# Finer inputs, early shares of the latent keys, one sum of squares under the key factors, and second values placed one at a time

### What is the reference?

```python
proj = rmsnorm(x) @ w_in                      # c_q 256, c_kv 128, k_idx 64, w_idx 8
c_q, c_kv, k_idx = rmsnorm(c_q), rmsnorm(c_kv), rmsnorm(k_idx)
q_idx = (c_q @ w_qidx).reshape(S, 8, 64)
q_lat = einsum('shd,chd->shc', (c_q @ w_uq).reshape(S, 16, 64), w_uk)
score = einsum('qh,qhs->qs', w_idx, relu(einsum('qhd,sd->qhs', q_idx, k_idx)))
idx = top_k(where(causal, score, -inf), 128)  # per query
logits = q_lat @ c_kv[idx].T + rel_bias[bucket(q - idx)]
o = softmax(logits) @ c_kv[idx] @ w_uv        # 16 heads
x = x + o @ w_o
x = x + square(relu(rmsnorm(x) @ w_up)) @ w_down
```

### What does the change do?

It has these parts.

- The inputs come in eight DMAs, a feature tile each. The smaller inputs are issued in another order: `caus` and `x` move ahead, `w_uq` behind them.
- For the first three tiles (`EARLY_KEYS`) TensorE makes the latent keys' shares with the tile, four products each, into four banks; the remaining five tiles' products stay behind the scores (`rest_of_latent_keys`). `ckv_mm` is counted per key block.
- The squares are scaled so that VectorE can add `ssum` and `ksq` into one tile, `both`, and TensorE needs four products of one column ahead of the fifth score, not eight. Four products that sum `ssum` alone move behind the factors, with the queries' sum.
- The factors are written by GpSimd in one instruction, the last product of the Newton step spread over 96 columns per block, and TensorE transposes them (four transposes). The diagonal matrices are gone. The factors now stand behind the first key block and ahead of the bias product.
- The scores go round three banks, not four. The squares of the queries are taken ahead of the ReLUs.
- The causal mask is added in the first head's weighted add; L628 goes. The logits are kept negated, so that VectorE's reduction gives the negated maximum at once; L645 goes. The inverse sums are a reciprocal of two columns and a copy that spreads it, not a reciprocal of 128 columns.
- The second values are placed one product at a time, behind the transposes of heads 1, 2, 3 and 4, and VectorE takes them at its heads 4, 5, 6 and 7. VectorE scales a pair's output two heads later than before.

The diff, cut to its core (left out: tile and semaphore declarations, banks, signs):

```diff
-MASKED, NOT_YET, TAKEN = -1e30, -3e38, -3.4e38
+MASKED, NOT_YET, TAKEN = -1e30, -1e30, -3.4e38
...
-X_PARTS = ((0, 1), (1, 2), (2, 4), (4, 6), (6, 7), (7, 8))
+X_PARTS = tuple((k, k + 1) for k in range(KT))
...
-SCORE_BANKS, LATENT_BANKS = (6, 7, 0, 1), (1, 0, 4, 3)
+SCORE_BANKS, LATENT_BANKS = (0, 1, 2), (0, 1, 2, 3)
+EARLY_KEYS = 3
...
+ODD_VALUES = (4, 5, 6, 7)
...
-    sp.dma_start(wuq[:, :, :], w_uq).then_inc(wuq_in, 16)
+    sp.dma_start(caus, causal).then_inc(caus_in, 16)
     sp.dma_start(relb, rel_bias).then_inc(rel_in, 16)
     sp.dma_start(onehot, buckets).then_inc(rel_in, 16)
+    sp.dma_start(x[:, :], own_x).then_inc(xo_in, 16)
+    sp.dma_start(wuq[:, :, :], w_uq).then_inc(wuq_in, 16)
     sp.dma_start(vec[:, :], vectors).then_inc(vec_in, 16)
-    sp.dma_start(caus, causal).then_inc(caus_in, 16)
-    sp.dma_start(x[:, :], own_x).then_inc(xo_in, 16)
     sp.dma_start(wuk[:, :, :], w_uk).then_inc(wu_in, 16)
     sp.dma_start(wuv, w_uv).then_inc(wu_in, 16)
...
-    pool.wait_ge(ksum_rdy, 2)
-    pool.tensor_scalar(v4, ss5[:, 0:4], EPS, EPS * EPS, ALU.mult, ALU.add).then_inc(step4, 1)
-    pool.wait_ge(step4, 1)
-    pool.tensor_tensor(v4, v4, ksum, ALU.add).then_inc(step4, 1)
...
-    pool.wait_ge(r4_rdy, 1)
-    for b in range(KB):
-        pool.tensor_scalar(rdiag[:, b, :], ident[:, :], r4[:, b:b + 1], None, ALU.mult).then_inc(rdiag_rdy, 1)
...
+    pool.wait_ge(ksum_rdy, 1)
+    inverse_root(v4, y4, t4, [step4, 0])
+    pool.tensor_tensor(factors, y4.unsqueeze(2).to_broadcast([P, KB, ROWS]), t4.unsqueeze(2).to_broadcast([P, KB, ROWS]),
+                       ALU.mult).then_inc(factors_rdy, 1)
+    pool.wait_ge(stat_rdy, 2)
+    pool.tensor_scalar(v5, ss5, EPS * EPS, None, ALU.add).then_inc(step5, 1)
+    pool.wait_ge(stat_rdy, KB + 3)
...
-        act.activation(sqk[:, k % 2, :], xkT[:, k, :], ACT.Square, scale=D ** -0.5).then_inc(sqk_rdy, 1)
...
+    act.wait_ge(qi0_rdy, 1)
+    for n in range(2):
+        act.activation(cqsq[:, ROWS * n:ROWS * n + ROWS], newest_first(ps[:, 2 + n, 0:ROWS]), ACT.Square,
+                       scale=D_CQ ** -0.5).then_inc(cqsq_rdy, 1)
...
-            act.activation(ss5[:, 0:4], ps[:, 2, 208:212], ACT.Copy).then_inc(ksum_rdy, 1)
-            act.activation(ksum, ps[:, 2, 212:216], ACT.Copy).then_inc(ksum_rdy, 1)
+            act.activation(v4, ps[:, 3, 408:412], ACT.Copy).then_inc(ksum_rdy, 1)
...
-    for n in range(2):
-        act.activation(cqsq[:, ROWS * n:ROWS * n + ROWS], newest_first(ps[:, 2 + n, 0:ROWS]), ACT.Square,
-                       scale=D_CQ ** -0.5).then_inc(cqsq_rdy, 1)
+    act.activation(revs, ps[0:HEADS, 0, 0:REV], ACT.Copy).then_inc(rev_rdy, 1)
+    act.wait_ge(cqsum_mm, 1)
     act.wait_ge(ones_rdy, 2)
+    act.activation(ss5[:, 0:4], ps[:, 3, 412:416], ACT.Copy).then_inc(stat_rdy, 1)
...
-    act.activation(junk[0:ROWS, :], x[:, :], ACT.Square, scale=D ** -0.5, accum_out=ss5[0:ROWS, 4:5]).then_inc(stat_rdy, 1)
-    act.wait_ge(cqsum_mm, 1)
-    act.activation(ms5[0:ROWS, 4:5], ps[0:ROWS, 2, 216:217], ACT.Copy).then_inc(stat_rdy, 1)
...
     for b in range(KB):
-        act.activation(kvsq[:, b, :], ps[:, 5, P * b:P * b + P], ACT.Square, scale=D_CKV ** -0.5,
+        act.wait_ge(ckv_mm, b + 1)
...
+    dve.wait_ge(ssum_add, KT - 1)
+    dve.tensor_scalar(both[IDX_DIM:P, :], ssum[IDX_DIM:P, :], EPS * EPS / (P - IDX_DIM), None, ALU.add).then_inc(both_rdy, 1)
+    dve.wait_ge(ksq_rdy, 1)
+    dve.tensor_tensor(both[0:IDX_DIM, :], ssum[0:IDX_DIM, :], ksq, ALU.add).then_inc(both_rdy, 1)
...
-    dve.wait_ge(ssum_add, KT - 1)
+    dve.wait_ge(caus_in, 16)
...
         if h == 0:
-            ins = dve.tensor_scalar(score, relu_s[:, 0, :], wsc[:, 0:1], None, ALU.mult)
+            ins = dve.scalar_tensor_tensor(score, relu_s[:, 0, :], wsc[:, 0:1], caus, ALU.mult, ALU.add)
...
-    dve.tensor_tensor(score, score, ps[0:ROWS, 6, :], ALU.mult).then_inc(scaled, 1)
-    dve.wait_ge(caus_in, 16)
+    dve.tensor_tensor(score, score, ps[0:ROWS, 2, :], ALU.mult).then_inc(scaled, 1)
     dve.wait_ge(scaled, 1)
-    dve.tensor_tensor(score, score, caus, ALU.add).then_inc(scaled, 1)
-    dve.wait_ge(scaled, 2)
...
-    for t in range(HEADS + 4):
+    for t in range(HEADS + 6):
...
-            dve.tensor_tensor_reduce(lg[:, t, :], lg[:, t, :], score, 1.0, -3e38, ALU.add, ALU.max,
-                                     rmax[:, t:t + 1]).then_inc(lgd_rdy, 1)
-            dve.wait_ge(lgd_rdy, t + 1)
-            dve.tensor_scalar(nmax[:, t:t + 1], rmax[:, t:t + 1], -1.0, None, ALU.mult).then_inc(nm_rdy, 1)
-        if t == 4:
-            for i in range(KB, 2 * KB):
-                dve.wait_ge(val_mm, i + 1)
-                dve.tensor_copy(val[:, i - KB, 512:1024], ps[:, 6 + i % 2, :]).then_inc(val_rdy, 1)
-        if t % 2 == 1 and 3 <= t < HEADS + 2:
+            dve.tensor_tensor_reduce(lg[:, t, :], lg[:, t, :], score, 1.0, 3e38, ALU.add, ALU.min,
+                                     nmax[:, t:t + 1]).then_inc(nm_rdy, 1)
+        if t in ODD_VALUES:
+            i = KB + ODD_VALUES.index(t)
+            dve.wait_ge(val_mm, i + 1)
+            dve.tensor_copy(val[:, i - KB, 512:1024], ps[:, 6 + i % 2, :]).then_inc(val_rdy, 1)
+        if t % 2 == 1 and 3 <= t < HEADS + 3:
             pair = (t - 3) // 2
-            two = sums[:, 2 * pair:2 * pair + 2]
+            two = slice(2 * pair, 2 * pair + 2)
             dve.wait_ge(ex_rdy, 2 * pair + 2)
+            dve.reciprocal(isum[:, two], sums[:, two]).then_inc(is_rdy, 1)
+            dve.wait_ge(is_rdy, pair + 1)
             if pair >= 2:
                 dve.wait_ge(ot_mm, pair - 1)
-            dve.reciprocal(tiles(rsum[:, pair % 2, :], D_HEAD), two.unsqueeze(2).to_broadcast([ROWS, 2, D_HEAD])).then_inc(
+            dve.tensor_copy(tiles(rsum[:, pair % 2, :], D_HEAD), isum[:, two].unsqueeze(2).to_broadcast([ROWS, 2, D_HEAD])).then_inc(
                 rc_rdy, 1)
-        if t % 2 == 1 and t >= 5:
-            pair = (t - 5) // 2
+        if t % 2 == 1 and t >= 7:
+            pair = (t - 7) // 2
             dve.wait_ge(ot_mm, pair + 1)
             dve.tensor_copy(rows_rsum[:, pair % 2, :], ps[:, 4 + pair % 2, 0:ROWS]).then_inc(rt_rdy, 1)
             dve.wait_ge(rt_rdy, pair + 1)
...
+        if k < EARLY_KEYS:
+            pe.wait_ge(ckvw_rdy, k + 1)
+            for b in range(KB):
+                latent_keys(b, k)
...
+        if h == 1:
+            pe.wait_ge(wT_rdy, 1)
...
             pe.wait_ge(qi_rdy, 1)
-        if h >= 4:
-            pe.wait_ge(sc_relu, h - 3)
-        pe.matmul(ps[0:ROWS, SCORE_BANKS[h % 4], :], qiT[half, h // 2, :], kidT[half, :], start=True, stop=True).then_inc(
+            pe.wait_ge(cqsq_rdy, 2)
+            pe.transpose(ps[0:ROWS, 3, 400:408], wT, ident[IDX_DIM:KW_COLS, IDX_DIM:KW_COLS]).then_inc(wsc_mm, 1)
+        if h >= 3:
+            pe.wait_ge(sc_relu, h - 2)
+        pe.matmul(ps[0:ROWS, SCORE_BANKS[h % 3], :], qiT[half, h // 2, :], kidT[half, :], start=True, stop=True).then_inc(
...
-            pe.wait_ge(ksq_rdy, 1)
-            pe.wait_ge(ssum_add, KT - 1)
+            pe.wait_ge(both_rdy, 2)
...
-                pe.matmul(ps[:, 2, 208 + b:209 + b], ssum[:, P * b:P * b + P], ones[:, 0:1], start=True, stop=True)
-                last = pe.matmul(ps[:, 2, 212 + b:213 + b], ksq[:, P * b:P * b + P], ones[0:IDX_DIM, 0:1], start=True,
-                                 stop=True)
+                last = pe.matmul(ps[:, 3, 408 + b:409 + b], both[:, P * b:P * b + P], ones[:, 0:1], start=True, stop=True)
...
+    def rest_of_latent_keys(b):
+        for k in range(EARLY_KEYS, KT):
+            last = latent_keys(b, k)
+        last.then_inc(ckv_mm, 1)
     pe.wait_ge(ckvw_rdy, KT)
+    rest_of_latent_keys(0)
+    pe.wait_ge(factors_rdy, 1)
+    pe.wait_ge(sc_relu, 6)
     for b in range(KB):
-        for k in range(KT):
-            last = latent_keys(b, k)
-        if b == 0:
-            pe.wait_ge(rel_in, 32)
-            pe.wait_ge(sc_relu, 6)
-            pe.matmul(ps[0:HEADS, 7, 0:REV], relb, onehot, start=True, stop=True).then_inc(rev_mm, 1)
-        if b == 1:
-            pe.wait_ge(sc_relu, 5)
-            for part in range(KB):
-                pe.wait_ge(rdiag_rdy, part + 1)
-                r = pe.matmul(ps[0:ROWS, 6, P * part:P * part + P], ones[:, 0:ROWS], rdiag[:, part, :], start=True, stop=True)
-            r.then_inc(scale_mm, 1)
-    last.then_inc(ckv_mm, 1)
-    pe.wait_ge(cqsq_rdy, 2)
+        last = pe.transpose(ps[0:ROWS, 2, P * b:P * b + P], factors[:, b, :], ident[:, :])
+    last.then_inc(scale_mm, 1)
+    pe.wait_ge(rel_in, 32)
+    pe.wait_ge(sc_relu, 7)
+    pe.matmul(ps[0:HEADS, 0, 0:REV], relb, onehot, start=True, stop=True).then_inc(rev_mm, 1)
+    pe.wait_ge(ksum_rdy, 1)
+    for b in range(KB):
+        pe.matmul(ps[:, 3, 412 + b:413 + b], ssum[:, P * b:P * b + P], ones[:, 0:1], start=True, stop=True)
...
     last.then_inc(cqsum_mm, 1)
+    for b in range(1, KB):
+        rest_of_latent_keys(b)
     pe.wait_ge(wuq_in, 16)
```

(12 more changed lines are left out.)

82 lines of the change are left out of this document (39 added, 43 removed).

### Where does the old version spend its time?

One profiled execution on the slowest core, in us unless ns is written; L12 is line 12 of the kernel. 1 busy time (PEld: TensorE's weight loads), 2 busy tenths in 40 slices (PEclk: granted clock), 3 DMA queues, 4 the chain that ended last, 5 costly groups with the idle time before them and its releaser, 6 DMA issues.

```text
span 323.1 us, 5447 instructions; the slowest of 8 cores (320.2 to 323.1 us)
## 1 busy us (share of the span) xinstructions
PE 301.3 (93%) x2271; PEld 151.6 (47%) x2271; DVE 117.7 (36%) x281; ACT 109.0 (34%) x286; POOL 20.4 (6%) x42
## 2 busy tenths in 40 slices
PE   6799989977999999999999999999989999999990
PEld 5576972334564453353344336655555533333320
DVE  1566499968683300000000024587953200000004
ACT  2355266784470110120022003587846101101202
POOL 1004224440000000000000000000000000000000
PEclk9797999999699999999999999999999999999997
DMA  7997499999536499999999999999999999999921
GB/s 164 310 302 271 131 251 333 309 336 319 187 133 226 139 286 338 351 334 328 342 344 346 338 342 320 308 342 336 341 333 329 344 324 354 325 354 324 354 104 33
DMA packets 15195, 93.56 MB, mean 290 GB/s; under 512 B 1617, under 2 KB 3329, under 8 KB 4802
## 3 DMA queue, kind: packets, MB, share of 16 engines
q1 hardware_dynamic: 15170, 93.21, 88.0%
HBM read 92.92 MB, written 0.28 MB: 288 GB/s over the span
## 4 chain that ended last, share of the span: by engine, by line
PE 81%; ACT 9%; DVE 5%; DMA 3%; issue 1%; SPq 0%; DVEq 0%
PE ps L971 42%; PE ps L979 11%; ACT attn_b L512 5%; PE ps L945 4%; DMA ring<-first_in 3%; PE ps L836 3%; PE ps L933 2%; PE ps L847 2%; PE ps L1189 2%; PE ps L856 2%; PE ps L955 2%; PE ps L830 2%; PE ps L1013 2%; PE ps L876 2%; PE ps L1094 1%
## 5 line engine op out<-in xcount | busy, mean ns | idle before, releaser
L971 PE MATMUL ps<-ring,sc 128*64 128x512 f32 (+1 forms) x448 | 88.8, 543 | 0.3 <-DVE sc L681 0.3
L971 PE MATMUL ps<-ring,attn_b 128*64 128x512 f32 x256 | 56.5, 595 | 0.0
L971 PEld LDWEIGHTS ps<-ring,sc 128*64 128x64 f32 x448 | 30.8, 138 | 47.9 <-issue 42.0
L971 PEld LDWEIGHTS ps<-ring,attn_b 128*64 128x64 f32 x256 | 17.8, 137 | 34.7 <-issue 34.7
L459 ACT ACTIVATE attn_b<-ps 128x512 f32<-128x512 f32 x8 | 4.8, 598 | 83.3 <-PE ps L971 63.3
L693 DVE SCALAR_TENSOR_TENSOR x<-ps,small,x 32x256 f32<-32x256 f32 x4 | 1.9, 481 | 80.3 <-PE ps L979 80.2
L979 PE MATMUL ps<-ring,sc 128*32 128x256 f32 (+1 forms) x576 | 26.5, 334 | 0.0
L512 ACT ACTIVATE attn_b<-sc,vec 128x64 f32<-128x64 f32 x96 | 24.4, 342 | 3.6 <-DVE sc L727 3.6
L979 PEld LDWEIGHTS ps<-ring,sc 128*32 128x32 f32 x576 | 16.4, 110 | 13.7 <-issue 8.0
L810 DVE SCALAR_TENSOR_TENSOR x<-ps,small,x 64x512 f32<-64x512 f32 x2 | 1.5, 747 | 57.7 <-PE ps L971 57.7
L945 PE MATMUL ps<-attn_b 128*96 128x512 f32 x32 | 15.1, 610 | 0.9 <-ACT attn_b L414 0.9
(11 more groups left out here) (172 smaller groups left out, 322.6 us busy)
## 6 DMA issues: line engine op xcount, KB each, us to landing
ring<-weights SPq DMA_DIRECT2D x80, 1024.0 KB, 24.0
ring<-first_in SPq DMA_DIRECT2D x2, 968.0 KB, 11.3
ring<-first_in SPq DMA_DIRECT2D x3, 484.0 KB, 13.5
ring<-reversed_bias SPq DMA_DIRECT2D x1, 1344.0 KB, 14.4
ring<-w_uq SPq DMA_DIRECT2D x1, 1024.0 KB, 18.4
ring<-w_qidx SPq DMA_DIRECT2D x1, 512.0 KB, 15.8
attn_b<-w_uk SPq DMA_DIRECT2D x1, 512.0 KB, 19.0
attn_b<-w_uv SPq DMA_DIRECT2D x1, 512.0 KB, 19.9
```

What stands on the lines that cost most here:

```text
L971: mm = pe.matmul(ps[OWN * half:OWN * half + OWN, bank, 0:n], side, w[:, n * half:n * half + n], start=first, stop=last)
```

### What were the times without the change?

| | us |
|---|---|
| median of 3 runs | 324.94 (324.21 to 325.14) |
| the profiled execution, its own time | 324.89 |
| its span, from the first to the last instruction, slowest core (0) | 323.1 |
| spans of the eight cores | 320.2 to 323.1 |
| core 0: PE busy | 301.3 |
| core 0: DVE, ACT, POOL busy | 117.7, 109.0, 20.4 |

### Faster or slower?

The edit saved 3.3% of the run time.

The changed kernel took 317.2 us (median of 4: 313.80, 314.42, 319.97 and 338.65), the kernel before 325.04 on the same chip (median of 4, 324.21 to 325.47). The ratio is 0.9667, with 0.963 to 0.9703 as its 95% interval: 3.3% faster, some 314.2 us. On another chip the same kernel took 313.59 (median of 4, 313.19 the lowest) against 324.78, ratio 0.9644 (0.962 to 0.9669). It is no part of the 3.3%, came in one of the eight executions of the changed kernel on the two chips and in none of the eleven of the kernel before, and leaves that execution 1.6% faster.

The account below looks back on a forecast made before the run. TensorE bounds the chain: inputs 20.6, plus 24.7 and 1.7 to the logits at 47.0, 17.2 to the first exponential, 33.2 to the last sum, 216.4 behind it: span 313.8, time 315.6 us; range 312.5 to 319.5.

Parts of the forecast that it names:

- The third part: First exponential to the attention's last sum: 33.2 us of TensorE's work against 40.9 before, with no half-clock stretch.
- inputs' products end: Front: TensorE's last product for the inputs ends at 20.6 us, against 21.43 on core 0 before.
- wait for `w_qidx`: Between inputs and index queries: the transfer is still first of the small inputs, so no wait was counted.
- to the logits, without waits: TensorE's work from the inputs' end to the logits: 23.0 us, from core 6's 25.5 at full clock.
- wait for the factors: Behind scores and one key block: TensorE waits 1.7 us for GpSimd's spread, from +8.5 to +10.2; ends 1.4 to 2.5.
- half clock in front: Before the logits: one half-clock stretch of 3.4 us stays on the slowest core, costing 1.7 us.
- logits to first exponential: Start of the logits to ScalarE's first exponential: 17.2 us as before, from 47.0 to 64.2.
- so I count -1.0: Scores: four one-column products fewer ahead of the fifth score save 1.2 us, counted as 1.0 because a ReLU holds score seven.
- The first (a stall or half clock in the probabilities): Rival in the probabilities: second values gate the maxima or the half clock stays; 317.3 to 319.0 us, chance 0.18.
- The second (the front gives nothing): Rival up to the first exponential: only the third part gains; 317.2 us, up to 318.5, chance 0.16.
- The third (the stream sets the end): Rival in the MLPs: the weights' stream keeps its time and sets the end; about 323 us, chance 0.05.
- The fourth, a long half clock before the logits: Rival in front: new wait and sparse one-column products keep half clock until the logits, 13 us more; 327 us, chance 0.03.

Follow-up runs that it names:

- after_again: The changed kernel run once more, unedited, on another chip: 313.59 us, ratio 0.9644 to the kernel before; its profiled execution took 313.76.
- values_together: The changed kernel with the four second values again behind the fourth head's transposes, taken in a row by VectorE: 319.92 and 320.25 us, ratio 0.9848.
- before_values_single: The kernel before with only the second values placed singly, behind heads 1 to 4: 318.16 us, ratio 0.9787.
- vector_old_forms: The changed kernel with a second instruction per reduction and the 128-column reciprocal on VectorE: first exponential to last sum 34.8 us instead of 33.3.
- no_early_keys: The changed kernel with EARLY_KEYS = 0, all latent products behind the scores: 316.14, 318.21, 321.56 and 341.05 us.
- the first execution: The changed kernel's first profiled execution, unedited: 319.97 us, with core 5 at half clock for 13.7 us from 22.0 on.
- w_qidx_first: The changed kernel with `w_qidx` issued ahead of the last feature tile: inputs' end 21.95 us on average of cores 0 to 5; no time used.

### Why was the prediction right, and where its steps missed?

The time came out 1.4 to 2.2 us below 315.6 (314.2 and 313.4). The third part, which brings most of the gain, went as the prediction had it, number and mechanism. In the front all five terms were off, by 0.6 to 1.7 us. The steps, on the slowest core without half clock (core 7 of `after_again`):

| step | predicted | measured |
|---|---|---|
| inputs' products end | 20.6 | 19.80 |
| wait for `w_qidx` | 0 | 1.68 |
| to the logits, without waits | 23.0 | 23.62 |
| wait for the factors | 1.7 (1.4 to 2.5) | 0 |
| half clock in front | 1.7 | 0 |
| logits to first exponential | 17.2 | 17.19 |
| first exponential to last sum | 33.2 | 33.25 |
| after it, to the end of the span | 216.4 | 216.5 |

The misses in front are 2.3 us one way and 4.2 the other, so that the logits began only 1.9 early is in part luck. Of the signs that were to show it right, the wait for the spread didn't come, one exponential waited 1.29 and not under 1, and the last sum ended at 95.5, ahead of 96 to 99.

**The third part was right to a tenth**, and so was its reason. The sum was built as TensorE's own work, and TensorE is busy 0.99 of it. Its pieces hold too: the third head's transposes start 3.88 behind the first exponential (3.9 predicted),

```profile
66.17 0.52 PE L1029 MATMUL ps<-ident,ring 96*128 96x96 f32 x4
```

and two pairs with their output product repeat every 6.36 us, from 73.82 to 80.18. `values_together` and `before_values_single` show that the placement carries it, and `vector_old_forms` that VectorE's shorter share, which I had taken only as a check that it keeps up, is worth 1.5 us. Had I costed the placement alone by the same sum, I would have been 1.3 too low (34.5).

**The half clock in front was the term that failed most cleanly.** The prediction kept the stretch because the one-column products and a wait stood in the same place. The wait was not there, and a stretch of 3.4 us beginning at 26.8 to 28.7 came on none of 32 cores with the changed front (the two profiled executions, `values_together`, `no_early_keys`), against 9 of 16 with the old one (the kernel before and `before_values_single`). Two of the 32 had a longer stretch instead, from the start of the queries on. As seven cores of `no_early_keys` have no stretch at all, the early shares are not what removed it. Whether the four one-column products fewer did, or the order behind them, wasn't tried.

**The wait for the factors**: GpSimd's side was sized well. Counted from the queries' start, the spread began at +8.7 (predicted +8.8) and took 1.14 (predicted 1.4), so the factors were ready at +9.8, predicted +10.2. What was wrong was TensorE's arrival: +9.9, not +8.5. The step that failed is "so I count -1.0". At full clock the scores ended 8.48 behind the queries' start before, and 8.61 on every core now. The four one-column products fewer do save 1.2, but the scores lose 1.3. The products of two heads run side by side, four records in 1.10 us, if nothing holds the second head. With three banks instead of four the fourth score waits for the first ReLU (0.37) and the eighth for the fifth (0.68), and each time a pair falls apart. Core 6 before, the last four scores but for one record, and core 7 of `after_again`, the second pair, the last four, and the wait of the eighth:

```profile
27.01 1.93 PE L876 MATMUL ps<-sa 64*96 64x512 f32 x7
```

```profile
24.61 1.70 PE L889 MATMUL ps<-sa 64*96 64x512 f32 x4
...
27.22 2.87 PE L889 MATMUL ps<-sa 64*96 64x512 f32 x8
...
29.00 0.24 PEld L889 LDWEIGHTS ps<-sa 64*96 64x96 f32 x2 [0.68 <-ACT sa L381]
```

The first and the fifth ReLU wait for TensorE's own scores (0.32 and 0.70), so it is not VectorE that holds them. This is read from the timeline; no run put the fourth bank back. The cost was paid as slower scores, not as a wait, and the factors were through at nearly the predicted time (within 0.3). Behind them TensorE needed 13.8 to the logits, and 14.5 were predicted; 0.4 of that is that the four transposes take 0.64, where the products with the diagonal matrices took 1.04 on core 6 before.

VectorE's adds are late in another place. They ran from 25.30 to 32.69, 1.0 us of it idle, and held the multiply of the scores, not the transposed factors as the prediction had it. As VectorE has 2.0 us in hand there, it cost nothing.

The spread bears out one more thing. On core 7 it ran beside L628, whose operands are two in SBUF, and took 1.14 (1.13 or 1.14 on 15 of the 16 cores of the two executions), and the add that it met took 1.13, not 0.75; on core 5 of the first execution VectorE was idle for its first 0.3 us, and it took 0.82. The Trainium skill, "GPSIMD Engine Reference", section Specifications, names contention for the shared SBUF interfaces with such an instruction of VectorE; the trace agrees in direction. What was too high is the 1.8 that the prediction worked out from 1.1 and the bias add's factor of 1.66. The factor itself is left open, as the 0.82 wasn't taken with VectorE idle throughout.

**The wait for `w_qidx`** is what the prediction overlooked. It called the transfer "still first" of the small inputs, which is so, and costed nothing. The transfer had only just been hidden. In averages over the cores, it landed at 19.5 in the kernel before and at 19.1 in `before_values_single`, with the inputs' products ending at 21.0 and 20.1. In the four profiled executions with the changed front on the chips without stretches of 0.81 it landed at 19.9 to 20.3, and the products ended at 19.6 to 20.2. The widest gap is core 7's, issued at 5.36 and landed 16.1 later. SP issues it 1.4 us later on average than before (at 5.2 and not 3.8), as eight issues stand ahead of it and not six. That this is why it lands later is not shown: with six transfers it was issued at 3.8 again and landed at 20.2 in both runs, no earlier than with eight on that chip (19.8 to 20.2). What else differs from the kernel before is the order of the small inputs behind it. No run put that back, so the cause stays open.

**The rivals.** The first (a stall or half clock in the probabilities): no stretch from 62 to 300 on any core of the two executions, one wait of 1.29, nothing of it in the 33.3. With the top-k 4.35 us later it came on two cores of six. The second (the front gives nothing) is refuted by `no_early_keys`: the shares alone bring 2.5, though the rest of the front brings nothing at full clock. The third (the stream sets the end) is refuted by the unchanged 216.5. The fourth, a long half clock before the logits, was given 0.03 and is what core 5 of the first profiled execution shows, though set off at another place: not at the factors but at the end of the inputs. Its price was 5.5 us (29.10 from the queries to the logits, not 23.6), not 13, since the stretch ended after 13.7 us and didn't last until the logits. It didn't decide the sign: even that execution was 5 us faster than before.

### What carries over to other kernels?

When several waits stand in one stage, cost the stage as the bound engine's own work after the edit and check each other engine's share per turn against it; that sum held to 0.1 us. When a bank or buffer is taken out of a rotation, follow who gives it back and when: the fourth and eighth scores here waited for a ReLU that the old rotation didn't ask for, and lost 1.3 us by it, where the removed products saved 1.2. And an input that was hidden by 1 to 1.5 us is to be costed when the stage that hides it is made shorter; loading first only the half that is used first took the wait ahead of the queries away here.

### What did the runs show of the hardware?

A half clock can come to one core alone, at the end of the inputs, and it can be long. These are TensorE's waits there, on core 5 of the first execution, on core 3 of `no_early_keys` and on core 3 of `w_qidx_first`, which fell to half for 13.7, 6.8 and 13.7 us directly behind them:

```profile
19.64 0.69 PE L848 MATMUL ps<-ring 128*128 128x96 f32 x4 [1.11 <-DVE ring L589]
22.16 2.24 PE L866 MATMUL ps<-sa,ring 128*128 128x96 f32 x9 [0.97 <-DMA ring<-w_qidx]
```

```profile
18.10 0.69 PE L848 MATMUL ps<-ring 128*128 128x96 f32 x4 [0.89 <-DVE ring L589]
...
20.52 3.53 PE L866 MATMUL ps<-sa,ring 128*128 128x96 f32 x16 [0.87 <-DMA ring<-w_qidx]
```

```profile
20.11 0.69 PE L848 MATMUL ps<-ring 128*128 128x96 f32 x4 [1.82 <-DVE ring L589]
```

Each is a late last tile, with or without a wait for `w_qidx`. But no rule comes out of these waits. In `w_qidx_first` core 0 waited 1.87 for the last tile and didn't fall, core 1 waited 1.85 and fell for 3.4 us, core 4 waited 2.55 and fell for 10.2. In `values_together` core 3 waited 1.08 and 0.79, much as core 5 above did, and didn't fall, and core 7 of `after_again` didn't behind its 1.68 for `w_qidx` alone. So one execution of the changed kernel was 6 us longer (319.97) by one core's fall behind such waits; in `no_early_keys` core 3 alone was long in two of four executions, and only one of these was traced. That filling these waits with products that nobody reads would prevent it is a guess that wasn't tried. Also unexpected: the gap of 0.52 us behind VectorE's last add, which stood ahead of the mask's add before, stays when that add is gone and now stands ahead of the multiply.
